# First attention's compressed branch: scores of each head's own group only, and the reordering around it

**Profiler page.** The page is one execution under the profiler, slowest core; times in us unless marked ns, Lnnn a source line. Parts: engine busy times, 40 slices in busy tenths (PEclk is TensorE's granted clock), DMA queues, the critical chain, the costliest instruction groups (busy, mean ns, idle before and its releaser), DMA issues.

```text
span 1819.1 us, 29989 instructions
## 1 busy us (share of the span) xinstructions
PE 1700.5 (93%) x11719; PEld 1564.4 (86%) x11719; DVE 1135.2 (62%) x1646; ACT 821.7 (45%) x1236; POOL 37.8 (2%) x65
## 2 busy tenths in 40 slices
PE   7969999998999999999988789998999989789998
PEld 7947799997878999999987589997999989689997
DVE  4777566655756666766563366666656655666665
ACT  4466454335645433543352454334434354754333
POOL 0000000000000000000003110000000000000000
PEclk9979999999999999999999989999999999889999
DMA  7610255453425655454536345454445445045454
GB/s 272 207 60 1 70 178 201 175 182 128 141 71 199 227 208 204 154 208 173 187 140 195 106 162 208 173 191 166 174 175 201 177 137 185 3 139 208 173 194 152
DMA packets 56366, 295.88 MB, mean 163 GB/s; under 512 B 6640, under 2 KB 7024, under 8 KB 33776
## 3 DMA queue, kind: packets, MB, share of 16 engines
q1 hardware_dynamic: 52224, 281.33, 43.1%
q0 software_dynamic: 4080, 13.70, 2.5%
HBM read 292.77 MB, written 2.23 MB: 162 GB/s over the span
## 4 chain that ended last, share of the span: by engine, by line
PE 87%; DVE 6%; ACT 5%; issue 1%; DMA 1%; POOL 0%; DVEq 0%; SPq 0%; ACTq 0%; POOLq 0%
PE bank L880 18%; PE bank L882 18%; PE bank L881 18%; PE bank L1069 9%; PE bank L1038 3%; PE bank L1040 3%; PE bank L1042 3%; PE bank L899 2%; PE bank L1272 2%; PE bank L1127 1%; PE bank L1085 1%; PE bank L1107 1%; ACT att L597 1%; ACT whi L440 1%; DVE x L1510 1%
## 5 line engine op out<-in xcount | busy, mean ns | idle before, releaser
L880 PE MATMUL bank<-hthi,whi 128*128 128x256 f32 x2144 | 608.2, 284 | 0.0
L882 PE MATMUL bank<-hthi,wlo 128*128 128x256 f32 x2144 | 607.3, 283 | 0.0
L881 PE MATMUL bank<-htlo,whi 128*128 128x256 f32 x2144 | 607.3, 283 | 0.0
L1365 DVE TENSOR_TENSOR wlo<-raw,whi 128x2048 fp32r<-128x2048 f32 x175 | 401.1, 2292 | 103.1 <-ACT whi L440 103.1
L880 PEld LDWEIGHTS bank<-hthi,whi 128*128 128x128 f32 x2144 | 411.8, 192 | 6.7 <-issue 2.1
L881 PEld LDWEIGHTS bank<-htlo,whi 128*128 128x128 f32 x2144 | 411.8, 192 | 4.7
L882 PEld LDWEIGHTS bank<-hthi,wlo 128*128 128x128 f32 x2144 | 411.8, 192 | 0.0
L440 ACT ACTIVATE whi<-raw 128x2048 fp32r<-128x2048 f32 x175 | 334.0, 1908 | 38.7 <-PE bank L882 27.3
L523 ACT ACTIVATE tr<-tr 128x256 f32<-128x256 f32 x132 | 55.2, 418 | 641.8 <-DVE tr L1454 641.8
L1454 DVE TENSOR_TENSOR tr<-bank,rb 128x512 f32<-128x512 f32 x132 | 91.2, 691 | 225.6 <-PE bank L882 225.4
L1371 DVE TENSOR_TENSOR wlo<-raw,whi 128x1024 fp32r<-128x1024 f32 x174 | 212.2, 1219 | 28.4 <-ACT whi L448 28.2
(11 more groups left out here) (250 smaller groups left out, 1999.7 us busy)
## 6 DMA issues: line engine op xcount, KB each, us to landing
raw<-in_stream SPq DMA_DIRECT2D x176, 1024.0 KB, 5.5
raw<-in_stream SPq DMA_DIRECT2D x176, 512.0 KB, 3.6
wide<-in_wide POOLq DMA_DIRECT2D x7, 512.0 KB, 4.3
tr<-in_taps POOLq DMA_DIRECT2D x6, 512.0 KB, 3.6
xn<-gated POOLq DMA_DIRECT2D x12, 142.0 KB, 4.0
proj<-gated POOLq DMA_DIRECT2D x12, 142.0 KB, 3.1
gated<-proj POOLq DMA_DIRECT2D x8, 144.0 KB, 3.1
extra<-gated POOLq DMA_DIRECT2D x8, 142.0 KB, 3.4
```

Source lines behind the costliest of these rows:

```text
L880: nc.tensor.matmul(out, whi_, mhi, start=start, stop=False)
L881: nc.tensor.matmul(out, whi_, mlo, start=False, stop=False)
L882: return nc.tensor.matmul(out, wlo_, mhi, start=False, stop=stop)
L1365: V.tensor_tensor(wlo[:, s, 0:UA], raw[:, s, 0:UA], whi[:, s, 0:UA].bitcast(F32), ALU.subtract)\
```

**Starting point.**

- time, median of 3 runs: 1826.09 us (1823.67 to 1826.11)
- time of the profiled execution: 1820.93 us
- its span: 1819.1 us
- mean granted TensorE clock: 0.970
- TensorE busy: 1700.5 us, 93%
- VectorE busy: 1135.2 us, 62%
- ScalarE busy: 821.7 us, 45%
- TensorE's share of the chain that ended last: 87%

**Reference program.**

```python
k_cmp = rms_norm(compress(kc, pos_k, k_w1, k_b1, k_w2), kcmp_norm)   # 15 keys x 4 groups
v_cmp = compress(vc, pos_v, v_w1, v_b1, v_w2)
...
s_c = einsum('bqghd,bjgd->bghqj', qb, k_cmp) * scale - slopes * (tf[:, None] - cmp_mid[None, :])
p_c = masked_softmax(s_c, cmp_end[None, :] <= t[:, None])
o_c = einsum('bghqj,bjgd->bqghd', p_c, v_cmp)
...
# o_s and o_w: attention over all keys up to the query, with two other sets of keys and values
o = gb[..., 0:1] * o_c + gb[..., 1:2] * o_s + gb[..., 2:3] * o_w
return o.reshape(B, Q_BLOCK, NSA_HEADS * DH) @ w_out
```

**Patch.** A head is scored only against the 15 keys of its group, so softmax rows are 15 wide, not 60. Four heads of a group fill 60 columns and are transposed as one block. So that one head's 15 rows are picked out of the 60, the compressed values are computed once for each row of four copies and multiplied with a 0/1 column (`pick`) into `vz`. Half of the `k1` rounds move into the item loop, the loop's first two score products are issued before the transposes of the compressed probabilities, and the conversion of the output projection's first unit moves into the loop. Query scaling, GELU and key scaling change their order on VectorE.

```diff
-ROUNDS = [... ("k1", 4), ("pc0", 4), ("pc1", 4), ("nsa", 2 * H1),
+ROUNDS = [... ("k1", 2), ("pc0", 1), ("pc1", 1), ("nsa", 2 * H1 + 2),
+K1_GROUPS = [(0, 1), (4, 5), (2, 3), (6, 7)]
+K1_ITEM = 4
...
 # ScalarE
-            hi_a(U_CMP + 3)
             act.wait_ge(ev["w2_done"], 1)
...
+            for h in range(HPG):
+                ins = nc.scalar.activation(vz[:, :, h, :], gub[1][0:GJ, 0:G1 * DH].rearrange("p (g n) -> p g n", g=G1),
+                                           ACT.Copy, scale=cols[0:GJ, CO["pick"] + h:CO["pick"] + h + 1])
+            ins.then_inc(ev["vz_ready"], 1)
...
-            k1_copy(0)
             for t in range(NT):
+                k1_copy(t)
                 act.wait_ge(ev[f"cm{t}"], 1)
                 nc.scalar.activation(pr_cmp[t], sc_cmp[t], ACT.Exp).then_inc(ev[f"ce{t}"], 1)
-                k1_copy(t + 1)
-            k1_copy(3)
             for t in range(NT):
-                for q in range(4):
-                    ...
+                r = RD[f"pc{t}"]
+                act.wait_ge(s_tr, r + 1)
+                nc.scalar.activation(pct[t], tp[r % 2][0:GJ, :].rearrange("p (g n) -> p g n", g=G1), ACT.Copy)\
+                    .then_inc(s_tf[r % 2], 1)
+            def more_keys():
+                k1_copy(2)
+                k1_copy(3)
-            attention("nsa")
+            attention("nsa", {K1_ITEM: more_keys, 8: lambda: hi_a(U_OUT)})
...
 # TensorE, the item loop and what stands before it
                 scores(0)
                 scores(1)
+                if entry is not None:
+                    entry()
...
-                        nc.tensor.matmul(out, vcmp[:, :], pct[t][:, h, :], start=True, stop=False)
+                        nc.tensor.matmul(out, vz[:, h // HPG, h % HPG, :], pct[t][:, h // HPG, :], start=True, stop=False)
...
+            q1_rounds(0)
             pe.wait_ge(ev["gelu_ready"], 1)
-            for v in range(2): ...                       # four products with w2
+            for half in range(2):
+                nc.tensor.matmul(gub[0][0:GJ, 0:DH], hid_k[:, half, :], w2[:, half, :], start=half == 0, stop=half == 1)
+            for g in range(G1):
+                for half in range(2):
+                    ins = nc.tensor.matmul(gub[1][0:GJ, g * DH:(g + 1) * DH], hid_v[:, half, g, :], w2[:, 2 + half, :], ...)
+            q1_rounds(2)
...
-                    ins = nc.tensor.matmul(acc[2 - 2 * t + c // 4][:, at:at + 2 * GJ], qT[:, c, t * P:(t + 1) * P],
-                                           kcz[:, :, :].rearrange("p m n -> p (m n)"), start=True, stop=True)
+                    own_group = slice(c // 2 * NCMP, (c // 2 + 1) * NCMP)
+                    ins = nc.tensor.matmul(acc[2 + t][:, 2 * c * NCMP:2 * (c + 1) * NCMP], qT[:, c, t * P:(t + 1) * P],
+                                           kcz[:, :, own_group], start=True, stop=True)
...
+            def compressed():
+                for t in range(NT):
+                    pe.wait_ge(ev[f"cp{t}"], 1)
+                    rounds(f"pc{t}", 1, P, lambda q: [(GJ, P, pr_cmp[t][:, g * GJ:(g + 1) * GJ]) for g in range(G1)])
-            attention("nsa")
+            keys(k1_round(0))
+            keys(k1_round(1))
+            taken("k1", 2)
+            attention("nsa", entry=compressed, besides={K1_ITEM: more_keys})
...
 # VectorE
-            ... both tiles of q scaled, then GELU's polynomial, then the q1 copies, then gelu_ready
+            q_scaled(0)
+            ... GELU's polynomial ...
+            q_scaled(1).then_inc(ev["qn_ready"], 1)
+            ... gelu_ready, then the q1 copies, then kcd, then kd ...
-            lo_a(U_CMP + 3)
...
-                for b in range(2):
-                    w = 8 * GJ
-                    ins = V.tensor_tensor(sc_cmp[t][:, b * w:(b + 1) * w], biasc[:, k:k + w], acc[2 - 2 * t + b][:, 0:w], ALU.add)
-                own(ins)
+                w = H1 * NCMP
+                own(V.tensor_tensor(sc_cmp[t], biasc[:, t * w:(t + 1) * w], acc[2 + t][:, 0:w], ALU.add))
                 sv = sc_cmp[t].rearrange("p (h n) -> p h n", h=H1)
                 own(V.tensor_reduce(cst[:, 0, :], sv, AX, ALU.max))
-                V.tensor_tensor(sv, sv, cst[:, 0, :].unsqueeze(2).to_broadcast([P, H1, GJ]), ALU.subtract)
+                V.tensor_tensor(sv, sv, cst[:, 0, :].unsqueeze(2).to_broadcast([P, H1, NCMP]), ALU.subtract)
...
-            attention("nsa")
+            attention("nsa", {10: lambda: lo_a(U_OUT)})
```

More of the change, by code:

```diff
@@ L50 @@
 FC = FF // P
+HPG = H1 // G1
 TAPS = 31
@@ L77 @@
         ("mix_pre", 16), ("q_norm", 1), ("kcmp_norm", 1), ("kslc_norm", 1), ("kwin_norm", 1),
-        ("b1", 4), ("pos", 32), ("w2", 256), ("kv_c_norm", 2), ("q_a_norm", 3), ("knope", 1),
+        ("b1", 4), ("pick", HPG), ("pos", 32), ("w2", 256), ("kv_c_norm", 2), ("q_a_norm", 3), ("knope", 1),
         ("qnope", 1), ("b_pw1", 16), ("ln_g", 8), ("ln_b", 8), ("b_dw", 8),
@@ L91 @@
 for _n, _w in (("ident", 128), ("ones", 128), ("causal", 512), ("mask", 512), ("dist", 512),
-               ("valid", 2), ("cos", 64), ("sin", 64), ("biasc", 2 * H1 * GJ)):
+               ("valid", 2), ("cos", 64), ("sin", 64), ("biasc", 2 * H1 * NCMP)):
     KO[_n] = _at
@@ L141, in projection_plan @@
     return plan
-ROUNDS = [("op_attn", 4), ("kcvc", 2), ("hx", 1), ("q1", 4), ("kcmp", 1), ("k1", 4), ("pc0", 4), ("pc1", 4), ("nsa", 2 * H1),
+ROUNDS = [("op_attn", 4), ("kcvc", 2), ("hx", 1), ("q1", 4), ("kcmp", 1), ("k1", 2), ("pc0", 1), ("pc1", 1), ("nsa", 2 * H1 + 2),
           ("op_f1", 4), ("r_f1", 1), ("op_kv", 4), ("op_bq", 4), ("op_ckv", 1), ("op_qa", 2), ("k2", 4),
@@ L178, with k1_round, item_round @@
 AFTER_POST = (5, 6, 7, 8, 9)
+K1_GROUPS = [(0, 1), (4, 5), (2, 3), (6, 7)]
+K1_ITEM = 4
+def k1_round(r):
+    return RD["k1"] + r if r < 2 else RD["nsa"] + K1_ITEM + r - 2
+def item_round(kind, i):
+    return RD[kind] + i + (2 if kind == "nsa" and i >= K1_ITEM else 0)
 def item_blocks(kind, i):
@@ L222, in build @@
         pw = sb("pw", [P, 2, 16])
-        vcmp = sb("vcmp", [GJ, DH])
         kcd = sb("kcd", [GJ, 2, DH])
@@ L268, in build @@
         kd = tr[:, 6144:8192].rearrange("p (t g d n) -> p t g d n", t=NT, g=8, d=2)
-        pct = [xn[0:GJ, :, :].rearrange("p t n -> p (t n)").rearrange("p (h n) -> p h n", h=H1),
-               tr[0:GJ, 6144:8192].rearrange("p (h n) -> p h n", h=H1)]
+        pct = [xn[0:GJ, 0, t * 512:(t + 1) * 512].rearrange("p (g n) -> p g n", g=G1) for t in range(NT)]
+        hid_k = att[:, 720:840].rearrange("p (a n) -> p a n", a=2)
+        hid_v = att[:, 1536:2016].rearrange("p (a g n) -> p a g n", a=2, g=G1)
+        vz = xn[0:GJ, 1, :].rearrange("p (g h n) -> p g h n", g=G1, h=HPG)
         kc2 = xn[:, :, :].rearrange("p t n -> p (t n)").rearrange("p (v a b n) -> p v a b n", v=2, a=2, b=2)
         hx = att[0:GJ, 1024:1536]
-        sc_cmp = [att[:, 0:H1 * GJ], proj[:, NT * IN_W:NT * IN_W + H1 * GJ]]
-        pr_cmp = [att[:, 1024:1024 + H1 * GJ], att[:, 2048:2048 + H1 * GJ]]
+        sc_cmp = [att[:, 0:H1 * NCMP], proj[:, NT * IN_W:NT * IN_W + H1 * NCMP]]
+        pr_cmp = [att[:, 1024:1024 + H1 * NCMP], att[:, 2048:2048 + H1 * NCMP]]
         xflat = xn[:, :, :].rearrange("p t n -> p (t n)")
@@ L332, in build @@
             "blk_ready", "sq1_ready", "ss1_ready", "qn_ready", "kd_ready",
-            "hx_ready", "gelu_in", "gelu_sig", "gelu_ready", "w2_done", "kcd_ready",
+            "hx_ready", "vz_ready", "gelu_in", "gelu_sig", "gelu_ready", "w2_done", "kcd_ready",
             "gates_ready", "cs0", "cs1", "cm0", "cm1", "ce0", "ce1", "cp0", "cp1", "kz_zeroed",
@@ L482, in sqrt @@
                     act.wait_ge(s_rs, RSTD[name])
-                r = vcmp.shape[0] if name == "kcmp" else P
+                r = GJ if name == "kcmp" else P
                 nc.scalar.activation(std[0:r, at:at + cnt], ss[0:r, at:at + cnt], ACT.Sqrt,
@@ L563, in post_mixer, with attention @@
                 sqrt(f"post{k}", 2, D, EPS)
-            def attention(kind):
+            def attention(kind, besides={}):
                 base, cnt = ITEM0[kind], NITEM[kind]
@@ L593, in attention @@
                         act.wait_ge(s_bia, g + 1)
-                        act.wait_ge(s_tr, RD[kind] + max(i - 1, 0))
+                        act.wait_ge(s_tr, item_round(kind, i - 2) + 1 if i >= 2 else RD[kind])
                         for b in range(2):
@@ L602, in attention @@
                     if 1 <= i <= cnt:
-                        g, r = base + i - 1, RD[kind] + i - 1
+                        g, r = base + i - 1, item_round(kind, i - 1)
                         w = P * len(item_blocks(kind, i - 1))
@@ L608, in attention @@
                         nc.scalar.activation(s_pt[:, g % 2, 0:w], tp[r % 2][:, 0:w], ACT.Copy).then_inc(s_tf[r % 2], 1)
+                    if i in besides:
+                        besides[i]()
             hi_a(0)
@@ L669, in k1_copy @@
             def k1_copy(r):
-                rr = RD["k1"] + r
+                rr = k1_round(r)
```

(88 more changed lines are left out.)

5 lines of the change are left out of this document (removed).

**After the run.** The edit hardly moved the run time (-0.32%).

| | before | after |
|---|---|---|
| time, median | 1826.10 us (1820.52 to 1830.32, 20 runs) | 1821.78 us (1813.61 to 1825.64, 20 runs) |
| ratio | 1 | 0.9968, 95% interval 0.9957 to 0.9980 |
| span of the profiled execution | 1819.1 us | 1815.5 us |
| mean granted clock | 0.970 | 0.971 |
| VectorE's first item of the loop | 127.05 us | 115.64 us |

The ratio is worth 5.8 us of 1826.1. The two medians are 4.3 us apart, the means of the same runs (1826.30 and 1820.53) 5.8 us. The interval is clear of 1 and ends at the bound of 0.2%. In the two traces the loop ends 6.9 us earlier; 3.6 us of that are left at the end of the span.

The account below looks back on a forecast made before the run. It took a serial chain to bound the kernel up to 127.05 us, then TensorE in the loop (15.02 of 16 us). 13 - 3 - 1 - 1 = 8 us saved, with a little caution, gave 1818 us, range 1811.5 to 1823.

Parts of the forecast that it names:

- the fewer rounds: Before the loop: ScalarE loses six of eight compressed-probability copies; listed among its savings, with no time of its own.
- VectorE's softmax falls from about 13 us to 5 or 6: Compressed softmax before the loop: passes over 240 columns, not 960, take 0.4 us each instead of 1.15 to 1.22.
- the narrower scores come about 2 us sooner: Compressed score products before the loop: being narrower, they reach VectorE about 2 us sooner.
- VectorE's first item at about 114 us, 13 us earlier: Start of the 32-item loop: VectorE begins its first item at about 114 us, the 13 us gain in the sum.
- Some is given back inside the loop: Inside the 32-item loop: 3 us lost to key rounds, 1 to conversions and 1 to a lower clock.
- 3 us for the keys: Inside the loop: two returning key rounds, about 1 us of TensorE each, and two thirds of a 2.8 us ScalarE stall.
- 1 for the conversions: Inside the loop: conversions of 1.89 us on ScalarE and about as much on VectorE exceed the slack, costing 1 us.
- 1 for the clock: At the loop's start: a TensorE that worked less beforehand may enter at the lower clock, costing 1 us.
- The rival in which VectorE paces the loop at each interruption: In the loop: key copies and conversions desynchronise it, low clock lasts several items; costs 15 us, 1828 us; slower: 0.04.

**Why the prediction was right, and where its sum was not.**

The prediction said 1818 us, 8 us less than before, since the 32-item loop would start 13 us earlier and give 5 back. Measured were 1821.78 us, a ratio of 0.9968 (0.9957 to 0.9980), 5.8 us less. Direction and range held; the size was too large by 2 us, and its largest term had the wrong content. That the sum came so near is partly luck: the prediction credited some 7 to 8 us to VectorE's shorter passes, through which the path to the loop did not go, and listed the fewer rounds, which made most of the gain, without a price.

**The main cause** is the number of transpose rounds between the compressed softmax and the loop. Before, the two tiles' probabilities took eight rounds on TensorE and eight copies on ScalarE, and VectorE sat idle for 5.82 us before its first item; after, two rounds and two copies, and no idle time. Two altered kernels that were measured together differ in this number alone, both with the loop's first scores behind the rounds. With eight rounds the ratio was 1.0016 (1.0001 to 1.0031), so all of the gain was gone; with two it was 0.9980 (0.9966 to 0.9994), 6.6 us lower. Among their runs with a granted clock of 0.969 to 0.971 the medians are 1823.9 us (four runs) and 1818.8 us (eight), and 1824.4 us (twelve) for the kernel before on that chip: 5.1 us for the rounds. In the traces it took 13.9 us from ScalarE's first key copy to its first exponential of the loop with eight rounds, 10.4 with two, 9.8 in the changed kernel and 16.8 before the change.

The rest of what the traces show on this way is ScalarE's too. Two key rounds left it: with them put back it was 3.3 us longer and the loop 1.3 us shorter, though the ratio did not tell that from nothing (0.9970 against 0.9968). And the two exponentials of the compressed softmax took 0.40 us each, not 1.00.

**The step that failed: "VectorE's softmax falls from about 13 us to 5 or 6", counted as time on the path.** The passes did shrink as estimated (0.40 us for 240 columns). But the chain of work that the profile follows back from the end does not pass through them, neither before nor after: from the scores it goes to the key transposes, then to ScalarE's copies, its table load and its exponentials, then to the transposes of probabilities. The columns are start, length, engine, tile and line; before, then after:

```profile
104.37 6.33 PE bank L1208 x32
110.69 0.45 PE bank L899 x4
111.17 0.68 ACT tr L677
112.56 1.28 ACT L687
113.86 1.00 ACT att L687
...
120.15 3.52 PE bank L899 x16
126.33 0.70 PE bank L1085 x4
127.05 0.43 DVE att L1587
```

```profile
103.64 4.77 PE bank L1241 x32
108.41 0.92 PE bank L1249 x4
110.75 1.28 ACT L707
112.05 0.40 ACT att L707
114.00 2.90 PE bank L1106 x8
116.90 1.72 PE bank L920 x8
119.14 0.87 ACT att L612 x4
```

Before the change VectorE had the first tile ready for the exponential at 111.84 us and ScalarE began it at 113.86, after a key copy (1.38 us) and the table load (1.28 us); after it, at 107.0 and 112.05. With VectorE's passes made as long as before in the changed kernel, the ratio was 0.9978 (0.9966 to 0.9990), 1.8 us more with overlapping intervals. Against the key copy, VectorE's first item moved by 2.7 us and the first exponential by 0.5 us. So of the 7 to 8 us at most 2.7 were on the path, and by the first exponential 0.5. The Trainium skill, "ScalarE: Activation LUTs", section "What ACT_TABLE_LOAD costs", puts a table load at about 1283 ns for every set. The trace agrees on the load, 1.28 us. The same section adds a drain of about 1380 ns; here the load began 0.01 us after the copy before it and the exponential 0.02 us after the load, so the path paid 1.3 us and not 2.7.

**The step that failed beside it: "the narrower scores come about 2 us sooner".** Columns cut from 120 to 30 hardly shorten these products. At half the clock VectorE could begin 3.87 us after the first product before the change, and 3.73 us after it in the kernel with only the order turned back (its two rounds stood ahead of the loop's first scores again). In the changed kernel's own trace it was 2.08 us, 1.8 us sooner, but there the clock was full over that time: the 2 us came true by the clock and not by the width. Each product is preceded by a weight load of 128 columns of queries, 333 ns long at half the clock and 192 at full, with 30 columns as with 120:

```profile
L1208 PEld LDWEIGHTS bank<-kcz,tr x32: 192/333/333, 104.3 to 110.3; 128*128 128x128 f32 x32
```

```profile
L1241 PEld LDWEIGHTS bank<-kcz,tr x32: 288/333/333, 104.3 to 110.8; 128*128 128x128 f32 x32
```

The first line is before, the second the changed kernel with the order turned back; the three numbers are the least, median and greatest length in ns. The Trainium skill, "TensorE: Matmul & The Clock Gate", section "LDWEIGHTS (loading the stationary operand)", says that the load goes by the columns of the stationary operand; the trace agrees, as far as the load does not depend on the moving columns. That the load is what binds was not tried alone.

**"VectorE's first item at about 114 us, 13 us earlier"**: it was 115.64, 11.4 us earlier. But it was the wrong landmark. The changed order lets VectorE begin before the compressed probabilities are transposed, and their copies now stand in front of ScalarE's first exponential. That came 8.8 us earlier, and of those 1.8 us are in the start of the first key copy (109.36 against 111.17). That start is not reliably the change's: in the six traces with one part altered that copy started at 111.87 to 114.16 us, since the scores began at 103.92 to 106.21 us there, against 103.64, and ran wholly at half the clock, 7.00 us against 4.77. The scores were forecast to start about 1 us earlier; they started 0.7 us earlier (103.64 against 104.37).

**"Some is given back inside the loop"**, 3 us for the keys, 1 for the conversions, 1 for the clock: right in kind. The loop took 2.0 us more from first exponential to last product (81.20 against 79.25), not 5, and its trace had no half-clock stretch at its end, where the one before had 3.4 us of it. The split was off: the keys cost 1.3 us there, by the trace of the kernel with all key rounds ahead of the loop again, and with the conversions taken out of the loop the ratio was 0.9957 (0.9941 to 0.9972), about 2 us better than the change, with overlapping intervals. Its trace lacks TensorE's longest wait for VectorE, 2.0 us. The rival in which VectorE paces the loop at each interruption and the low clock lasts through several items, 15 us in all, did not occur: the loop took 2.0 us more, and from 120 us on it had full clock in the changed kernel's trace.

**Slips in the sum.** The key rounds' share was given as 1 us of TensorE for each of two rounds and two thirds of a stall of 2.8 us; that adds up to 3.9 us and not to 3. ScalarE was said to lose half of 2.78 us of key copies; the row of 2.78 us has four copies, which are two of the four rounds, so all of it left the serial part. VectorE's passes over all columns were counted as four a tile; the trace before has five (bias, maximum, subtraction, sum, scaling), which is what makes 13 us for two tiles.

**The lower clock** was named as a risk at the loop's start. There it was: 0.52 of full over 112 to 120 us, and the scores of the loop's first two items, eight rows of the trace, took 2.90 us, where sixteen such rows took 2.86 us at full clock before. That is about 1.5 us, where 1 was forecast. Beyond that, where the half-clock stretches fall differs from kernel to kernel and run to run, and moves single traces by some microseconds.

**What stays open.** The kernel with eight rounds put back took 8.8 us more than the changed one. In the traces its loop ended 13.9 us later: 4.8 us stand before the first key copy, 4.1 between it and the first exponential, and 5.0 inside the loop, where 11 us ran near half the clock. Only the 4.1 are surely the rounds'; whether the lower clock follows from them was not tested. Moving the two key rounds, turning the order and moving the conversions are each worth less than the intervals can tell. And that the lead shrank from 6.9 to 3.6 us in and behind the convolution stage was seen in one pair of traces; that it is chance was not tested.

**What to carry to other kernels.**

When a serial stretch before a pipelined loop shrinks, count rounds, not columns: each round here was a transpose, a copy of 0.59 us and two hand-overs, and 8 rounds made into 2 were worth more than VectorE passes four times narrower. Before crediting a faster engine, follow what the next engine does first, in the profile's chain of the kernel before: VectorE's 13 us of softmax were not on it, since a key copy and a table load of 2.7 us stood before the exponential. And judge a loop's start by the first operation that the whole pipeline waits for, not by the first that begins.

**What was not expected of the hardware.**

TensorE's clock in the stretch before the loop differed between kernels with the same score products. In the changed kernel's trace TensorE had worked for 1.6 of the 4 us before the scores, and the granted clock fell to half (1.2 of 2.4 GHz) while they ran: 1.00 over their first 2.1 us, 0.57 over the next 2.7. They took 4.77 us there, and 7.00 us in the traces of the six altered kernels, which had half the clock all through. Edits of 1 or 2 us upstream were swamped by that: the exponential moved ahead of the key copy saved 1.2 us in the chain, while the scores came out 2.2 us longer in the same trace than in the changed kernel's. VectorE at 240 columns took 0.40 or 0.41 us whatever the pass, a reduction or an element-wise one.
